# Spreading gate values over experts: one-hot tiles from three engines, compares with a row in PSUM, up products in five pieces

## The chip, the core and the metric

The kernel runs on one core of a Trainium2 chip, as one program. The metric is the device time of an execution in microseconds. The core has TensorE for matrix products (into PSUM), VectorE, ScalarE and GpSimd for elementwise work, and SyncE, which here issues the weight loads. In the profile they are called PE (with PEld for its weight loads), DVE, ACT, POOL and SP. Each engine works off its own queue in order; they meet by semaphores.

## What is computed

The reference chains three transformer blocks on 256 tokens of width 1024 in fp32. The change lies in the last part of the third block, a feed-forward layer with 16384 experts of which every token uses 8 x 16:

```python
def peer_ffn(xn, w_q, keys1, keys2, u_tab, v_tab):
    q = (xt @ w_q).reshape(T, PEER_HEADS, PEER_QDIM)
    s1 = jnp.einsum('thd,hkd->thk', q[..., :half], keys1)
    s2 = jnp.einsum('thd,hkd->thk', q[..., half:], keys2)
    v1, i1 = lax.top_k(s1, PEER_TOPK)
    v2, i2 = lax.top_k(s2, PEER_TOPK)
    ...
    sv, pos = lax.top_k(cand, PEER_TOPK)
    eidx = jnp.take_along_axis(cidx, pos, axis=-1)      # i1 * 128 + i2
    gw = jax.nn.softmax(sv, axis=-1)
    ...
    u = jnp.take(u_tab, ec, axis=0)
    act = jnp.einsum('td,thkd->thk', xc, u)
    hact = jax.nn.gelu(act, approximate=False) * gc
    return jnp.einsum('thk,thkd->td', hact, jnp.take(v_tab, ec, axis=0))
```

## The kernel before

The kernel gathers nothing. It computes the up product of every expert for every token, multiplies by a gate value that is zero where the token does not use the expert, and takes all down products. Expert number i1 x 128 + i2 is row i1 of tile f = i2, so there are 128 tiles of 128 experts.

**Weights.** All weights come as one stream of slots of 128 x 1024 fp32 into a ring of four (loads issued by SyncE). Most slots are split into a high half (fp32r) and the remainder, the low half, so that three products high x high, high x low, low x high give nearly fp32 results. `Splitter` does this: ScalarE casts the high half (L473, semaphore `w_hi`) once the slot is loaded and a pair buffer is free; VectorE subtracts it to get the low half (L476, `w_lo`), waiting for `w_hi` of that slot. SyncE loads the next slot into the ring's place when `w_lo` has been counted up. In the 24 tiles ahead of the stage below, GpSimd makes the low halves, since VectorE is busy with the top-16 selections.

**The spread of gate values** is the stage of the change. For each token the 128 picks lie on the partitions: `selT[:, 0]` is i1, `selT[:, 1]` is i2, `selT[:, 2]` the gate value, one column per token. A product of two one-hot tiles of 128 x 128, `oh1` (gate value where the column number equals i1) and `oh2` (1 where it equals i2), spreads the gate values of one token over all 16384 experts. Four tokens make a group; there are 64 groups, and the one-hot tiles are double buffered. In group n:

- VectorE makes four `oh1` tiles (L2760: two operands per partition, equal and multiply) and the `oh2` tiles of tokens 0 and 1 (L2763: one operand), by comparing the row `iota` in SBUF. It does so for group n + 2 behind the multiply of group n (`onehots`).
- ScalarE makes the `oh2` tiles of tokens 2 and 3 as relu(1 - |i2 - iota|): two distances (L2037) and one rectifier over 256 columns (L2040).
- TensorE takes the four products of a group into bank n % 4 of PSUM (L1800, 8 instructions in the trace, as each fp32 product has two passes).
- VectorE multiplies the first 24 experts of each row into activations that are there already (L2775, `w_mul`); behind it ScalarE copies the other 104 columns to SBUF (L2049, `w_out`).

**Up products in between.** In the same stage twelve more up products are taken, one in every five groups: behind group 4 of each five TensorE takes all 24 products of one tile (`pe_peer_up`, L505). ScalarE casts a high half behind its one-hot work of group 2, and VectorE makes the low half behind its one-hots in the loop's turn 3:

```python
                if n + 2 < SEQ // 4:
                    onehot(n + 2)
                if n % 5 == 1 and n > 5:
                    early(NA + n // 5 - 1)
                if n % 5 == 2 and n // 5 < NB:
                    split.to(o + NA + 3 + n // 5)
```

These are ScalarE's lines in the loop over n; `early` is the gelu of an up product. The order is written out by hand: every engine's queue is its block in the program. Three pair buffers hold split slots, so a slot is split two up products ahead of its use.

Of the kernel before, what the change touches and what calls it, by code (L numbers as in the profile page):

```python
# [27 lines left out]
ACT = mybir.ActivationFunctionType  # L28
# [352 lines left out]
def build(nc, wstream, rows, mixrow, cols, diag, consts, relb, keys, x_tok, xT_in, memT_in, ws, out, tbuf):  # L381
    ctx = ExitStack()
    with ctx:
# [137 lines left out]
        def hold(slot):  # L521


            held.append(slot)
# [252 lines left out]
        def pe_peer_up(pe, f, i=0, step=0):  # L777

            s = STAGES["peer"]
            pe.wait_ge(S("hid_act"), H0 + f - 1 + step * i)  # L780
            slot = s.slot + peer_up(f)
            w = weights(pe, slot, i)
            for k in range(KD):
                x_part(pe, k)
                products(pe, psum[:, 4 + f % 2, 0:SEQ], part(w, slice(k * P, (k + 1) * P)),
                         [xpair[:, a, k, :] for a in (0, 1)], k == 0, k == KD - 1,
                         "hid_done" if k == KD - 1 else None)
            hold(slot)
# [606 lines left out]
        ohd = small[:, 768:1024].rearrange("p (b i) -> p b i", b=2)  # L1395
# [83 lines left out]
        def _(pool):  # L1479
# [57 lines left out]
            split.to(split.at + NA + 2)  # L1537


        @block.tensor  # L1540
        def _(pe):
# [252 lines left out]
            for n in range(SEQ // 4):  # L1794
                pe.wait_ge(S("oh_ready"), n + 1)
                pe.wait_ge(S("oh_act"), n + 1)
                if n >= 4:
                    pe.wait_ge(S("w_out"), n - 3)
# [6 lines left out]
                if n % 5 == 4 and n // 5 < NB:  # L1805
                    pe_peer_up(pe, NA + n // 5)
# [5 lines left out]
        def _(act):  # L1812
# [217 lines left out]
            def onehot(n):  # L2030
# [4 lines left out]
                for j in range(2):  # L2035
                    tok = n * 4 + 2 + j
                    ins = act.activation(ohd[:, j, :], iota, ACT.Abs, bias=selT[:, 1, tok:tok + 1], scale=-1.0)  # L2037
                ins.then_inc(S("oh_dist"), 1)
                act.wait_ge(S("oh_dist"), n + 1)
                act.activation(oh2[:, n % 2, 2:4, :], ohd, ACT.Relu, bias=ut[:, P - 1:P], scale=-1.0)\  # L2040
# [20 lines left out]
        def _(dve):  # L2061
# [690 lines left out]
            wait_tr(dve, Q["peer"] + 2)  # L2752

            def onehots(n):
# [3 lines left out]
                for j in range(4):  # L2758
                    tok = slice(n * 4 + j, n * 4 + j + 1)
                    ins = dve.tensor_scalar(oh1[:, n % 2, j, :], iota, selT[:, 0, tok], selT[:, 2, tok], ALU.is_equal,  # L2760
                                            ALU.mult)
                    if j < 2:
                        dve.tensor_scalar(oh2[:, n % 2, j, :], iota, selT[:, 1, tok], None, ALU.is_equal)  # L2763
# [4 lines left out]
            split.at = o + NA + 2  # L2768
# [3 lines left out]
            for n in range(SEQ // 4):  # L2772
# [6 lines left out]
                if n % 5 == 3 and n // 5 < NB:  # L2779
                    split.to(o + NA + 3 + n // 5)  # L2780
            dve.wait_ge(S("w_out"), SEQ // 4)
            dve_peer(dve, split)
# [38 lines left out]
```

## Time and profile before

| | us |
|---|---|
| median of three runs | 3336.26 |
| lowest, highest | 3334.61, 3341.1 |
| the profiled execution | 3330.96 |
| its span | 3329.2 |
| mean granted clock of TensorE (1 is 2.4 GHz) | 0.955 |
| TensorE busy | 3088.9 (93%) |
| VectorE busy | 2024.8 (61%) |
| ScalarE busy | 1333.9 (40%) |
| GpSimd busy | 83.4 (3%) |

The rows below come from the page of the profiled execution and from queries of its trace. In a timeline a row has its start, its duration, the engine, the line of the program, the operation, output <- input with shapes, and how many instructions it merges; brackets give the idle time of the engine ahead of it and what ended that. A wait for several semaphores is put down to one of them. Matmul ends are modelled, and spans on POOL are rough. The granted clock is 1.0 at 2.4 GHz and 0.5 at 1.2 GHz.

### The profile page before, as it was taken

How to read it: one execution, taken by the hardware profiler on the slowest of the kernel's cores; microseconds unless marked ns; L12 is line 12 of the kernel's file. 1: busy time of each engine (PE TensorE's matmuls, PEld its weight loads, DVE VectorE, ACT ScalarE, POOL GpSimd, SP SyncE). 2: the span in 40 equal slices, each digit the busy share in tenths (PEclk: the TensorE clock that was granted, in tenths of full speed). 3: DMA queues.
4: the chain of work that ended last, by engine and by line, in shares of the span. 5: the costliest groups of instructions: out<-in, count | busy, mean ns of one | idle time of the engine just before them, and what ended most of it. 6: DMA issues, size and time to landing. Idle time of an engine off the chain costs nothing.

```text
span 3329.2 us, 52333 instructions
## 1 busy us (share of the span) xinstructions
PE 3088.9 (93%) x19008; PEld 2713.1 (81%) x19008; DVE 2024.8 (61%) x3634; ACT 1333.9 (40%) x1954; POOL 83.4 (3%) x67
## 2 busy tenths in 40 slices
PE   8997889998999999999999989888998789999999
PEld 8986667798998798998798866876598778888887
DVE  5564462656557655557656644785289866676665
ACT  4432422444445334435344432333145854443343
POOL 0000000000000000000000000000024000000000
PEclk9999689999999999999999958998999999999999
DMA  7556134454655455555455503413443135555554
GB/s 248 184 165 196 57 118 166 133 184 169 214 184 182 171 187 172 192 186 178 151 184 178 198 18 135 137 34 133 158 145 128 52 127 189 189 188 175 182 181 145
DMA packets 141278, 525.80 MB, mean 158 GB/s; under 512 B 16154, under 2 KB 16154, under 8 KB 138320
## 3 DMA queue, kind: packets, MB, share of 16 engines
q1 hardware_dynamic: 134768, 490.79, 44.0%
q0 software_dynamic: 5520, 30.97, 2.8%
q8 instruction: 94, 1.54, 0.2%
q10 hardware_dynamic: 848, 2.10, 0.2%
q14 instruction: 48, 0.39, 0.0%
HBM read 520.65 MB, written 3.15 MB: 157 GB/s over the span
## 4 chain that ended last, share of the span: by engine, by line
PE 81%; DVE 13%; DMA 2%; issue 2%; ACT 1%; SPq 0%; ACTq 0%; DVEq 0%
PE psum L505 73%; DMA ring<-wstream 2%; PE psum L1655 2%; PE psum L1217 1%; DVE wpair L476 1%; DVE small L2760 1%; PE psum L1240 1%; DVE arena L2536 1%; PE psum L629 1%; PE psum L1800 1%; PE psum L1229 1%; PE psum L1640 0%; DVE hpair L2763 0%; DVE arena L2739 0%; DVE xpair L684 0%
## 5 line engine op out<-in xcount | busy, mean ns | idle before, releaser
L505 PEld LDWEIGHTS psum<-xpair,wpair 128*128 128x128 f32 x11712 | 1451.3, 194 | 91.1 <-DVE wpair L476 61.4
L505 PE MATMUL psum<-xpair,wpair 128*128 128x256 f32 x11712 | 1476.7, 286 | 50.3 <-DVE wpair L476 38.4
L476 DVE TENSOR_TENSOR wpair<-ring,wpair 128x1024 fp32r<-128x1024 f32 (+1 forms) x846 | 1024.3, 1220 | 775.9 <-ACT wpair L473 773.5
L473 ACT CAST wpair<-ring 128x1024 fp32r<-128x1024 f32 (+1 forms) x872 | 902.8, 1044 | 964.1 <-PE psum L505 832.6
L505 PE MATMUL psum<-wpair,hpair 128*128 128x512 f32 x3120 | 751.8, 392 | 7.7 <-DVE hpair L893 7.7
L505 PEld LDWEIGHTS psum<-wpair,hpair 128*128 128x128 f32 x3120 | 572.6, 189 | 120.4 <-issue 10.7
L505 PE MATMUL psum<-wpair,xpair 128*128 128x512 f32 (+3 forms) x1536 | 349.9, 389 | 16.1 <-DVE wpair L476 12.7
L505 PEld LDWEIGHTS psum<-wpair,xpair 128*128 128x128 f32 x1536 | 287.7, 193 | 76.7 <-DVE wpair L476 9.8
L868 ACT ACTIVATE small<-psum 128x256 f32<-128x256 f32 x132 | 50.7, 384 | 238.8 <-PE psum L505 238.8
L882 DVE TENSOR_TENSOR small<-small,psum 128x256 f32<-128x256 f32 x132 | 55.6, 421 | 143.5 <-ACT small L868 143.5
L904 ACT ACTIVATE small<-psum 128x256 f32<-128x256 f32 x92 | 35.4, 384 | 262.2 <-PE psum L505 262.2
L505 PE MATMUL psum<-ring,arena 128*128 128x512 f32 (+1 forms) x296 | 128.1, 594 | 2.3 <-ACT arena L641 2.0
L505 PEld LDWEIGHTS psum<-ring,arena 128*128 128x128 f32 x296 | 56.8, 193 | 71.5 <-issue 64.6
L893 DVE TENSOR_TENSOR hpair<-small,hpair 128x256 fp32r<-128x256 f32 x236 | 100.4, 425 | 8.1
L629 PE MATMUL psum<-kc,arena 128*128 128x128 f32 (+1 forms) x212 | 44.6, 377 | 63.3 <-DVE arena L641 14.5
L1800 PE MATMUL psum<-hpair,small 128*128 128x128 f32 x512 | 71.4, 289 | 30.3 <-DVE small L2760 29.1
L629 PEld LDWEIGHTS psum<-kc,arena 128*128 128x128 f32 (+1 forms) x212 | 34.9, 192 | 74.3 <-DVEq L2458 13.6
L1800 PEld LDWEIGHTS psum<-hpair,small 128*128 128x128 f32 x512 | 63.9, 199 | 36.9 <-DVE small L2760 34.0
L2760 DVE TENSOR_SCALAR small<-kc,small 128x128 f32<-128x128 f32 x256 | 81.8, 341 | 0.4 <-ACT small L641 0.4
L891 DVE CAST hpair<-small 128x256 fp32r<-128x256 f32 x236 | 69.4, 294 | 8.1
L476 POOL TENSOR_TENSOR wpair<-ring,wpair 128x1024 fp32r<-128x1024 f32 x26 | 62.5, 2409 | 172.5 <-DVE wpair L476 158.1
L954 DVE TENSOR_TENSOR small<-small,arena 128x256 f32<-128x256 f32 x92 | 60.9, 662 | 0.0
(315 smaller groups left out, 1810.1 us busy)
## 6 DMA issues: line engine op xcount, KB each, us to landing
ring<-wstream SPq DMA_DIRECT2D x934, 512.0 KB, 3.3
arena<-rows POOLq DMA_DIRECT2D x18, 1024.0 KB, 5.6
arena<-diag POOLq DMA_DIRECT2D x2, 1728.0 KB, 10.1
tbuf<-arena POOLq DMA_DIRECT2D x1, 2048.0 KB, 45.5
arena<-tbuf POOLq DMA_DIRECT2D x2, 1024.0 KB, 10.5
arena<-x_feat ACTq DMA_DIRECT2D x4, 256.0 KB, 8.7
res<-x_tok ACTq DMA_DIRECT2D x1, 1024.0 KB, 11.0
arena<-mem_feat POOLq DMA_DIRECT2D x1, 1024.0 KB, 5.1
```

The lines of the kernel that those rows point to most:

```text
L473: eng.copy(hi, raw).then_inc(S("w_hi"), 1)
L476: eng.tensor_tensor(wpair[:, 1, o % PAIRS, 0:w], raw, hi.bitcast(F32), ALU.subtract)\
L505: mm = pe.matmul(out_, a[i], b[j], start=start and n == 0, stop=stop_ and last)
L629: mm = pe.transpose(psum[0:r, 6 + q % 2, j * P:(j + 1) * P], src, ident)
L868: act.activation(gated(f0 + f), psum[:, 4 + (f0 + f) % 2, 0:SEQ], ACT.Silu).then_inc(S("hid_act"), 1)
L882: dve.tensor_tensor(whole(h), gated(h), psum[:, 4 + h % 2, SEQ:2 * SEQ], ALU.mult)\
L891: dve.tensor_copy(hpair[:, 0, h % 2, :], src).then_inc(S("hid_hi"), 1)
L893: dve.tensor_tensor(hpair[:, 1, h % 2, :], src, hpair[:, 0, h % 2, :].bitcast(F32), ALU.subtract)\
L954: dve.tensor_tensor(whole(h), gated(f), weight(f + step * i), ALU.mult).then_inc(S("hid_whole"), 1)
L1655: mm = pe.matmul(bank(st_out.tile + n, t), catT[:, WOUT_K[j], tt(t)], ws_[j][:, n * HALF:(n + 1) * HALF], start=(j == 0), stop=(j == KD - 1))
L1800: mm = pe.matmul(psum[:, n % 4, j * P:(j + 1) * P], oh1[:, n % 2, j, :], oh2[:, n % 2, j, :].bitcast(F32), start=True, stop=True)
L2760: ins = dve.tensor_scalar(oh1[:, n % 2, j, :], iota, selT[:, 0, tok], selT[:, 2, tok], ALU.is_equal, ALU.mult)
```

## The change

It touches only the spread of gate values.

- GpSimd makes the `oh2` tile of token 2 of each group (new loop, semaphore `oh_pool`), comparing `iota` in SBUF, and the low half of one slot behind its one-hot tiles of groups 3, 8, 13 and so on. TensorE waits for `oh_pool` too.
- ScalarE makes the `oh2` tile of token 3 alone: one distance, one rectifier over 128 columns.
- VectorE copies `iota` into bank 7 of PSUM once, and all of its compares read it there. It makes no low halves in this stage.
- TensorE takes the 24 up products in five pieces of 6, 6, 6, 3 and 3, one behind each group.

```diff
-        def pe_peer_up(pe, f, i=0, step=0):
+        def pe_peer_up(pe, f, i=0, step=0, ks=range(KD)):
             s = STAGES["peer"]
-            pe.wait_ge(S("hid_act"), H0 + f - 1 + step * i)
             slot = s.slot + peer_up(f)
-            w = weights(pe, slot, i)
-            for k in range(KD):
+            if ks[0] == 0:
+                pe.wait_ge(S("hid_act"), H0 + f - 1 + step * i)
+                weights(pe, slot, i)
+            w = [wpair[:, a, ORDER[slot][1] % PAIRS] for a in (0, 1)]
+            for k in ks:
...
-            hold(slot)
+            if ks[-1] == KD - 1:
+                hold(slot)
...
-        ohd = small[:, 768:1024].rearrange("p (b i) -> p b i", b=2)
+        ohd = small[:, 768:896]
+        iota_p = psum[:, 7, 0:P]
...
             split.to(split.at + NA + 2)
+            wait_tr(pool, Q["peer"] + 2)
+            for n in range(SEQ // 4):
+                if n >= 2:
+                    pool.wait_ge(S("w_done"), n - 1)
+                pool.tensor_scalar(oh2[:, n % 2, 2, :], iota, selT[:, 1, 4 * n + 2:4 * n + 3], None, ALU.is_equal)\
+                    .then_inc(S("oh_pool"), 1)
+                if n % 5 == 3 and n // 5 < NB:
+                    split.step()
...
                 pe.wait_ge(S("oh_act"), n + 1)
+                pe.wait_ge(S("oh_pool"), n + 1)
...
-                if n % 5 == 4 and n // 5 < NB:
-                    pe_peer_up(pe, NA + n // 5)
+                if n // 5 < NB:
+                    pe_peer_up(pe, NA + n // 5, ks=((0, 1), (2, 3), (4, 5), (6,), (7,))[n % 5])
...
-                for j in range(2):
-                    tok = n * 4 + 2 + j
-                    ins = act.activation(ohd[:, j, :], iota, ACT.Abs, bias=selT[:, 1, tok:tok + 1], scale=-1.0)
-                ins.then_inc(S("oh_dist"), 1)
+                tok = n * 4 + 3
+                act.activation(ohd, iota, ACT.Abs, bias=selT[:, 1, tok:tok + 1], scale=-1.0).then_inc(S("oh_dist"), 1)
                 act.wait_ge(S("oh_dist"), n + 1)
-                act.activation(oh2[:, n % 2, 2:4, :], ohd, ACT.Relu, bias=ut[:, P - 1:P], scale=-1.0)\
+                act.activation(oh2[:, n % 2, 3, :], ohd, ACT.Relu, bias=ut[:, P - 1:P], scale=-1.0)\
...
+            chain(copy(iota_p, iota))
...
-                    ins = dve.tensor_scalar(oh1[:, n % 2, j, :], iota, selT[:, 0, tok], selT[:, 2, tok], ALU.is_equal,
+                    ins = dve.tensor_scalar(oh1[:, n % 2, j, :], iota_p, selT[:, 0, tok], selT[:, 2, tok], ALU.is_equal,
                                             ALU.mult)
-                    if j < 2:
-                        dve.tensor_scalar(oh2[:, n % 2, j, :], iota, selT[:, 1, tok], None, ALU.is_equal)
+                    if j in (0, 1):
+                        dve.tensor_scalar(oh2[:, n % 2, j, :], iota_p, selT[:, 1, tok], None, ALU.is_equal)
...
-                if n % 5 == 3 and n // 5 < NB:
-                    split.to(o + NA + 3 + n // 5)
             dve.wait_ge(S("w_out"), SEQ // 4)
+            dve.wait_ge(S("w_lo"), o + N0 + 2)
+            split.at = o + N0 + 2
```

GpSimd's queue, from its last load of constants on, before the change (L476 are the low halves of the 24 tiles ahead of the stage; brackets name the semaphores that an instruction waits for):

```order
L1533 DMA arena<-keys 128x2048 [waits y_normed]
L476 ISA
L476 TENSOR_TENSOR wpair<-ring,wpair 128x1024 [waits w_hi,w_lo]
L476 TENSOR_TENSOR wpair<-ring,wpair 128x1024 [waits w_hi] x25
L383 UNCONDITIONAL_BRANCH
```

And now (L1546 are its one-hot tiles, the first four those of groups 0 to 3):

```order
L476 TENSOR_TENSOR wpair<-ring,wpair 128x1024 [waits w_hi] x25
L1546 TENSOR_SCALAR hpair<-kc,small 128x128 [waits tr_out1,tr_out0]
L1546 TENSOR_SCALAR hpair<-kc,small 128x128
L1546 TENSOR_SCALAR hpair<-kc,small 128x128 [waits w_done] x2
L476 TENSOR_TENSOR wpair<-ring,wpair 128x1024 [waits w_hi]
L1546 TENSOR_SCALAR hpair<-kc,small 128x128 [waits w_done] x5
```

Behind the one-hot tile of group 3 stands a low half, which waits for a high half; behind it the tiles of groups 4 to 8, and so on, twelve times.

TensorE's queue at the start of the stage, before the change (L629 are the transposes of the picks, L1800 the products of the spread, L505 the up products; x20 are five groups):

```order
L505 MATMUL psum<-xpair,wpair 128x256 x576
L629 MATMUL psum<-kc,arena 128x128 x6
L1800 MATMUL psum<-hpair,small 128x128 x20
L505 MATMUL psum<-xpair,wpair 128x256 x24
L1800 MATMUL psum<-hpair,small 128x128 x20
```

And now, where L1813 is the line of the spread:

```order
L505 MATMUL psum<-xpair,wpair 128x256 x576
L629 MATMUL psum<-kc,arena 128x128 x6
L1813 MATMUL psum<-hpair,small 128x128 x4
L505 MATMUL psum<-xpair,wpair 128x256 x6
L1813 MATMUL psum<-hpair,small 128x128 x4
L505 MATMUL psum<-xpair,wpair 128x256 x6
L1813 MATMUL psum<-hpair,small 128x128 x4
L505 MATMUL psum<-xpair,wpair 128x256 x6
L1813 MATMUL psum<-hpair,small 128x128 x4
L505 MATMUL psum<-xpair,wpair 128x256 x3
L1813 MATMUL psum<-hpair,small 128x128 x4
L505 MATMUL psum<-xpair,wpair 128x256 x3
```

The 24 up products that stood in one run behind five groups stand behind each group in pieces.

## Rows read from the trace of the kernel before

**Rows 1.** The stage's window: busy PE, PEld, DVE, ACT, POOL; clock, DMA share, GB/s.

```profile
2556.00:2690.00 134.00, 104.00 (x801) 97.55 (x801) 116.36 (x459) 113.66 (x279) 0.00 (x0) 0.97 0.14 48
```

**Rows 2.** Waits in the stage: who waited for whom, us in total, times, longest.

```profile
PE psum L1800 <- DVE small L2760: 29.1, 36, 2.5
...
DVE arena L2775 <- PE psum L1800: 17.0, 15, 1.7
```

**Rows 3.** Timeline of one round of five groups; starts in us.

```profile
2590.39 0.25 DVE L2775 TENSOR_TENSOR arena<-arena,psum 128x96 f32<-128x96 f32 x1 [1.17 <-PE psum L1800]
...
2590.68 0.51 ACT L2049 COPY arena<-psum 128x416 f32<-128x416 f32 x1 [1.21 <-DVE arena L2775]
...
2591.08 0.69 ACT L2037 ACTIVATE small<-kc,small 128x128 f32<-128x128 f32 x2
...
2591.80 0.51 ACT L2040 ACTIVATE hpair<-small,kc 128x256 fp32r<-128x256 f32 x1
2591.98 0.24 DVE L2775 TENSOR_TENSOR arena<-arena,psum 128x96 f32<-128x96 f32 x1
...
2592.41 1.13 PE L1800 MATMUL psum<-hpair,small 128*128 128x128 f32 x8 [1.17 <-DVE small L2760]
...
2595.59 1.03 ACT L473 CAST wpair<-ring 128x1024 fp32r<-128x1024 f32 x1
...
2595.79 1.13 PE L1800 MATMUL psum<-hpair,small 128*128 128x128 f32 x8 [0.67 <-DVE small L2760]
...
2596.67 3.12 PE L505 MATMUL psum<-xpair,wpair 128*128 128x256 f32 x24
2596.75 1.22 DVE L476 TENSOR_TENSOR wpair<-ring,wpair 128x1024 fp32r<-128x1024 f32 x1
...
2599.63 1.95 PE L1800 MATMUL psum<-hpair,small 128*128 128x128 f32 x16
2600.72 0.25 DVE L2775 TENSOR_TENSOR arena<-arena,psum 128x96 f32<-128x96 f32 x1 [1.17 <-PE psum L1800]
...
2607.01 3.11 PE L505 MATMUL psum<-xpair,wpair 128*128 128x256 f32 x24
```

**Rows 4.** Timeline ahead of the stage: a cast on ScalarE, the low half on GpSimd.

```profile
2499.43 1.04 ACT L473 CAST wpair<-ring 128x1024 fp32r<-128x1024 f32 x1
...
2500.55 2.40 POOL L476 TENSOR_TENSOR wpair<-ring,wpair 128x1024 fp32r<-128x1024 f32 x1 [0.46 <-ACT wpair L473]
```

**Rows 5.** Groups of instructions in the stage: busy us, mean ns of one, idle before.

```profile
L2760 DVE TENSOR_SCALAR small<-kc,small 128x128 f32<-128x128 f32 x255 | 81.5, 341 | 0.0
...
L2037 ACT ACTIVATE small<-kc,small 128x128 f32<-128x128 f32 x127 | 44.2, 398 | 0.0
...
L2763 DVE TENSOR_SCALAR hpair<-kc,small 128x128 fp32r<-128x128 f32 x128 | 35.8, 280 | 0.0
...
L2040 ACT ACTIVATE hpair<-small,kc 128x256 fp32r<-128x256 f32 x64 | 32.5, 508 | 2.1
```

**Rows 6.** A group of VectorE over the whole span: input in PSUM, one operand per partition.

```profile
L2570 DVE TENSOR_SCALAR arena<-psum,arena 128x128 f32<-128x128 f32 x32 | 11.0, 342 | 0.0
```

**Rows 7.** Two casts of VectorE, SBUF to SBUF, at 2518.2 and 2520.3 us.

```profile
L2719 DVE CAST arena<-arena 128x256 f32<-128x256 uint32 x1 | 2.2, 2194 | 0.0
...
L2720 DVE CAST arena<-arena 128x256 f32<-128x256 uint32 x1 | 0.3, 280 | 0.0
```

**Rows 8.** GpSimd's smallest instruction, groups over the whole span.

```profile
L2813 POOL MEMSET const-float32-0.0<- 128x1 f32 x1 | 0.1, 103 | 0.3 <-issue 0.3
```

**Rows 9.** Windows of 1 us elsewhere, columns as in rows 1.

```profile
546.00:547.00 1.00, 0.55 (x6) 0.31 (x3) 1.00 (x2) 1.00 (x2) 0.00 (x0) 1.00 0.92 287
...
550.00:551.00 1.00, 0.72 (x4) 0.75 (x5) 1.00 (x3) 0.00 (x0) 0.00 (x0) 0.73 0.87 258
...
553.00:554.00 1.00, 1.00 (x7) 1.00 (x6) 0.00 (x0) 0.00 (x0) 0.00 (x0) 0.56 0.21 86
```

**Rows 10.** Timeline: a group of the spread while the granted clock was 0.5.

```profile
2657.78 2.04 PE L1800 MATMUL psum<-hpair,small 128*128 128x128 f32 x8 [0.20 <-issue]
```

More of the change, by code:

```diff
@@ L2767, in _ @@
             dve.wait_ge(S("w_lo"), o + NA + 2)
-            split.at = o + NA + 2
             onehots(0)
```

## The prediction

> **What bounds the kernel now.** The change touches one stage, the spread of gate values: 64 groups of four tokens between about 2557 and 2690 us, under 5% of the span, so I read only that stretch. First its window [rows 1]: of 134.0 us TensorE is busy 104.0, VectorE 116.4, ScalarE 113.7, GpSimd 0. No engine is full, so the engines take turns. The waits of the stretch [rows 2] show where: TensorE waits 29 us for one-hot tiles, and VectorE in turn waits 17 us for TensorE. Then the timeline of one round [rows 3]. I call a round five groups (0 to 4) with one up product: here the up products begin at 2596.67 and 2607.01, so a round takes 10.34 us, and 12 rounds and four groups make the stage.
>
> Inside the round VectorE sets the pace while it isn't held: its multiplies L2775 start at 2590.39 and 2591.98, 1.59 us for a multiply and six compares. Once a round it also does the low half of a weight slot (L476, 1.22 us), and once it stands 1.17 us, because the up product (24 products, 3.12 us) keeps TensorE from the next group. The waits name VectorE for the one-hots throughout; the times say that ScalarE is as late: its rectifier L2040 ends at 2592.31 (2591.80 + 0.51) and the products start at 2592.41. Both feed the same group, at nearly the same pace.
>
> **The change part by part.**
>
> *Up products in five pieces.* The 24 products stand as 6, 6, 6, 3 and 3 behind groups 0 to 4. Their time stays; the 1.17 us in which VectorE stood goes. Late next is VectorE's own pace. By itself this is worth up to 1.2 us a round.
>
> *Low halves from VectorE to GpSimd.* VectorE is rid of 12 x 1.22 us. On GpSimd the same instruction took 2.40 us in the stretch before, 0.08 us after the cast that it needs (2499.43 + 1.04, then 2500.55) [rows 4]. The loads that SyncE issues behind it are released a few us later; a slot that is split in one round is used two rounds on, so two rounds, some 20 us, cover the load.
>
> *Compares from a row in PSUM.* VectorE keeps six compares a group. From SBUF the one with two per-partition operands takes 0.341 us and the one with one 0.280 [rows 5]. An instruction of the same kind and size with one such operand that reads PSUM takes 0.342 [rows 6]. So a PSUM source costs 0.062 us more. For two operands no row shows a PSUM source; I add the same 0.062. Reading PSUM as cheaply as SBUF is the lower bound. A group then takes 1.59 + 6 x 0.062 = 1.965 us on VectorE; with the rounding of the timeline I calculate with 1.97. What PSUM buys is peace with GpSimd: a cast of 256 elements from SBUF to SBUF took 2.194 us while GpSimd worked and 0.280 while it did not [rows 7]. The Trainium skill ("VectorE: DVE Perf Modes", the section on the TRN2 errata) gives a fixed 58 cycles from SBUF and 120 from PSUM, with the doubled rate in SBUF alone; by that, an estimate, a PSUM compare costs 0.131 us more and not 0.062. The rows here show half of it, so I keep theirs; what the page's figure would give stands among the rivals.
>
> *A one-hot tile from ScalarE to GpSimd.* ScalarE makes one distance instead of two and rectifies 128 columns instead of 256. GpSimd's price for a compare of 128 elements has no row. Upper end: 2.40 us, as long as its 1024-element instruction; lower end: 0.10, its smallest fill [rows 8]. I take 0.40: an eighth of 2.40 is 0.30, plus that 0.10. The Trainium skill ("GPSIMD Engine Reference", section 3.1) has one-input work at 1.03 cycles an element against 2.6 for two; by it, an estimate, 128 elements need 0.11 us and the dispatch, and the sum would be some 3 us lower.
>
> *The new wait.* This is what decides. GpSimd's queue is: one-hots of groups 0 to 3, then the low half, then the one-hot of group 4. The low half waits for the high half, and ScalarE makes that (L473) only behind its copy of group 2 and its one-hot of group 4. Before, that cast ran from 2595.59 to 2596.62 while group 4 had started at 2595.79 [rows 3]: it was needed by nobody but VectorE, behind that. Now group 4 itself stands behind it. Counted from VectorE's multiply of group 2:
>
> - copy starts 0.29 later (2590.39 to 2590.68), the distance 0.40 after that (2591.08);
> - one distance takes 0.40 (398 ns) [rows 5], and 0.03 passes to the rectifier: 0.43;
> - rectifier with 128 columns: 0.508 less the 0.110 by which it exceeds a 128-column distance, less 0.10 of overlap: 0.30;
> - cast 1.03; start of GpSimd 0.08, low half 2.40; one-hot 0.40; start of the products 0.10.
>
> Together 5.43 us until group 4 starts. Its multiply follows 1.09 later (2599.63 to 2600.72 in rows 3), at 6.52. Three groups on VectorE, 3 x 1.97 = 5.91, lead to the next round's multiply of group 2. A round: 12.43 us, 2.09 more than now. VectorE, ScalarE and, behind them, TensorE stand meanwhile. Twelve rounds: +25.1. The last four groups make two more sets of compares (+0.8), and the copy of the row into PSUM stands once ahead of the first compare (+0.3). Sum +26.2.
>
> *The clock.* Group 3 starts 0.10 behind the multiply of group 2, takes 0.98, its piece 0.36; then TensorE idles from 1.44 to 5.43, 4.0 us each round. Now its idles in a running round are of the size of 1.17 us [rows 3]. In the rows of the granted clock an idle of 3.7 us (546.55 to 550.28) was followed by the lower level, 1.2 GHz, until 553.9 [rows 9]; two others of 3.1 to 3.2 us (at 278 and 2384 us) ended alike, and those of 2.2 to 3.0 us sometimes did. At that level a group's products take 2.04 us instead of 1.13 [rows 3, 10], 0.91 more, and group 4 is on the path. Twelve times 0.91 less the one such case already in the stage: +10.0. Lower end 0, upper end one more us a round.
>
> Sum: 26.2 + 10.0 = +36.2 us. The profiled execution took 3330.96 us (span 3329.2), which would become 3367.2. It lies 5.3 us under the median of the three runs, 3336.26; on that the forecast is 3372.5, say **3373 us**.
>
> **The rivals.**
>
> 1. *The clock holds* at 2.4 GHz through the idles: +26.2, 3363. For it: idles under 3 us often did no harm. Against: no idle of 3.1 us or more in the trace left it up. 17%.
> 2. *The other side: GpSimd's work hides.* If the high half were ready when GpSimd has made the one-hot of group 3, that is by the multiply of group 0 and not after that of group 2, its 2.40 us would fall into the time from the end of group 1, which frees the tile for group 3, to the start of group 4: three groups less one group's products, 3 x 1.97 - 1.1 = 4.8 us, in which 0.40 + 2.48 + 0.40 have room. Then VectorE alone paces: 5 x 1.97 = 9.85 a round, -0.49 x 12 + 1.1 = -4.8, 3332; with PSUM compares at the SBUF price 5 x 1.59 = 7.95, -2.39 x 12, 3308. Against: ScalarE's cast stands behind its copy of group 2, which waits for that multiply, and nothing moves it. 8%.
> 3. *PSUM compares as cheap as SBUF ones*: a round is 6.52 + 3 x 1.59 = 11.29, so +11.4 for 12 rounds and 0.3, with the clock's 10.0 a time of 3358. Against: the 0.062 us in two kinds of rows. 7%.
> 4. *PSUM compares twice as dear* as I have them: 0.40 us more in each of 36 groups on the path, 3387. (That is about the page's fixed cost above; the row of one operand speaks against it.) 5%.
> 5. *GpSimd's compare is long.* Each 0.1 us costs 1.2 us; from about 1.9 us on it paces every group, and at 2.40 a round is some 16.2 us and the time some 3410. Nothing but the missing row speaks for it. 8%.
>
> **How the numbers follow.** The forecast, with GpSimd's compare between 0.1 and 1.0 us, holds 3370 to 3380 and 55%. From 3346 (rival 3 with the clock up is 3348) to 3392 (forecast with the compare at 1.0 and most of the clock's upper end, or rival 4) lie the forecast and rivals 1, 3 and 4; left out are rival 2 and the worse part of rival 5, some 16%, and a few per cent of the unforeseen. A measurement of this kernel can tell about 0.2%, 6.7 us. Slower by more: everything but rival 2 and a little of the unforeseen, 90%; rival 2 divides into faster 5% and same 3%, to which 2% of the unforeseen come.
>
> **What would show it.** In the profile after: rounds of 12 to 14 us in place of 10.34; GpSimd's low half starting right behind ScalarE's cast and its next one-hot right behind the low half; TensorE idle about 4 us before every fifth group, with the one-hot tile of GpSimd as the releaser; a granted clock under 1.0 in those rounds; VectorE's compares 0.34 and 0.40 us long; no wait of a multiply behind up products. Wrong if the low half starts long after its cast was done (rival 2), if VectorE's compares read 0.28 and 0.34 (rival 3), or if the idles before group 4 are under 2 us.

## The result and the profile after

| | before | after |
|---|---|---|
| median, us | 3335.44 | 3376.77 |
| lowest, highest | 3332.34, 3341.1 | 3371.87, 3381.23 |
| the profiled execution | 3330.96 | 3381.23 |
| mean granted clock | 0.955 | 0.943 |
| stage: first to last multiply of VectorE | 2559.53 to 2689.15 = 129.6 | 2567.75 to 2737.10 = 169.4 |

The changed kernel is slower: the ratio of the medians is 1.0126, with a 95% interval of 1.0112 to 1.014. The forecast was 3373 us, with a range from 3346 to 3392. The profiled execution grew by 50.3 us. Of that, 39.7 lie in the stage, 8.2 ahead of its first multiply, where the two kernels differ only in the first one-hot tiles and the copy of the row, and the rest around it. The four executions after differ by 9 us among themselves; the profiled one is the longest, while the profiled one before is 1.4 us under the lowest of its four. I therefore judge the steps by the stage and the whole by the medians.

The window of the stage answers to [rows 1]: us, then busy PE, PEld, DVE, ACT, POOL with their counts, granted clock, DMA share, GB/s.

```profile
2556.00:2730.00 174.00, 117.18 (x775) 113.79 (x776) 127.65 (x435) 86.40 (x206) 64.65 (x74) 0.79 0.12 38
```

No engine is busy three quarters of the time (VectorE 127.65 of 174), and the granted clock fell from 0.97 to 0.79. The waits of the stage answer to [rows 2] (engine, line, releaser; us in total, times, longest):

```profile
PE psum L1813 <- POOL hpair L1546: 48.8, 12, 4.1
POOL wpair L476 <- ACT wpair L473: 46.7, 12, 4.0
DVE arena L2786 <- PE psum L1813: 44.5, 26, 3.8
```

Three waits of 44 to 49 us, two of them twelve times some 4 us, stand behind one another: VectorE's multiply waits for TensorE, TensorE for a one-hot tile of GpSimd, GpSimd's low half for ScalarE's cast. The timeline of one round shows them in order, and answers to [rows 3] (start, duration, engine, line; in brackets the idle time ahead and what ended it). In the changed kernel L2786 is the multiply, L2060 ScalarE's copy, L2049 and L2051 its distance and rectifier, L473 its cast, L476 GpSimd's low half, L1546 its one-hot tile, L1813 the products of the spread.

```profile
2615.61 2.34 POOL L476 TENSOR_TENSOR wpair<-ring,wpair 128x1024 fp32r<-128x1024 f32 x1 [4.00 <-ACT wpair L473]
...
2626.37 0.24 DVE L2786 TENSOR_TENSOR arena<-arena,psum 128x96 f32<-128x96 f32 x1
...
2626.65 0.51 ACT L2060 COPY arena<-psum 128x416 f32<-128x416 f32 x1 [0.45 <-DVE arena L2786]
...
2627.05 0.40 ACT L2049 ACTIVATE small<-kc,small 128x128 f32<-128x128 f32 x1
...
2627.48 0.40 ACT L2051 ACTIVATE hpair<-small,kc 128x128 fp32r<-128x128 f32 x1
...
2627.79 1.03 ACT L473 CAST wpair<-ring 128x1024 fp32r<-128x1024 f32 x1
...
2628.90 2.34 POOL L476 TENSOR_TENSOR wpair<-ring,wpair 128x1024 fp32r<-128x1024 f32 x1 [3.84 <-ACT wpair L473]
...
2631.22 1.18 POOL L1546 TENSOR_SCALAR hpair<-kc,small 128x128 fp32r<-128x128 f32 x2
...
2632.08 2.05 PE L1813 MATMUL psum<-hpair,small 128*128 128x128 f32 x8 [4.06 <-POOL hpair L1546]
...
2634.17 0.25 DVE L2786 TENSOR_TENSOR arena<-arena,psum 128x96 f32<-128x96 f32 x1 [3.81 <-PE psum L1813]
...
2642.97 2.34 POOL L476 TENSOR_TENSOR wpair<-ring,wpair 128x1024 fp32r<-128x1024 f32 x1 [4.01 <-ACT wpair L473]
...
2646.15 1.29 PE L1813 MATMUL psum<-hpair,small 128*128 128x128 f32 x8 [4.06 <-POOL hpair L1546]
...
2647.88 1.91 PE L1813 MATMUL psum<-hpair,small 128*128 128x128 f32 x8
```

Read it from the multiply of group 2 at 2626.37: the cast follows in ScalarE's queue at 2627.79, the low half 0.08 us after the cast, the one-hot of group 4 behind the low half, and group 4 starts at 2632.08, 5.71 us after that multiply. The low halves at 2615.61, 2628.90 and 2642.97 mark the rounds: 13.29 and 14.07 us. Eleven rounds between the first (2574.2) and the last (2724.2) have a mean of 13.64, against 10.34 before. Group 4 took 2.05 us in the first of the two rounds and 1.29 in the second, where the group behind it took 1.91. The clock in windows of 1 us says why (columns as in the window above; the first three rows are from the one round, the others from the next):

```profile
2630.00:2631.00 1.00, 0.00 (x0) 0.00 (x0) 0.36 (x2) 0.00 (x0) 1.00 (x1) 0.50 0.00 0
...
2632.00:2633.00 1.00, 0.92 (x4) 0.95 (x5) 0.00 (x0) 0.00 (x0) 0.40 (x1) 0.50 0.53 119
...
2636.00:2637.00 1.00, 1.00 (x8) 1.00 (x7) 0.70 (x3) 0.20 (x1) 0.42 (x1) 0.63 0.08 16
...
2646.00:2647.00 1.00, 0.85 (x7) 0.88 (x8) 0.00 (x0) 0.00 (x0) 0.47 (x1) 0.99 0.62 106
2647.00:2648.00 1.00, 1.00 (x7) 1.00 (x6) 0.52 (x3) 0.23 (x1) 0.46 (x1) 0.50 0.89 352
...
2650.00:2651.00 1.00, 1.00 (x10) 1.00 (x9) 1.00 (x5) 0.85 (x3) 0.49 (x1) 0.81 0.00 0
```

TensorE stood 4.06 us in both rounds. In the one the clock was at 1.2 GHz within the idle and until 2636; in the other it fell only at 2647, when group 4 was nearly done. It came back in the windows of 2636 and 2650. Last the groups of instructions in the stage, as in [rows 5] (busy us, mean ns of one, idle before):

```profile
L2772 DVE TENSOR_SCALAR small<-psum,small 128x128 f32<-128x128 f32 x256 | 97.2, 400 | 0.0
...
L2775 DVE TENSOR_SCALAR hpair<-psum,small 128x128 fp32r<-128x128 f32 x128 | 43.5, 339 | 0.0
L1546 POOL TENSOR_SCALAR hpair<-kc,small 128x128 fp32r<-128x128 f32 x64 | 38.2, 601 | 67.4 <-PE psum L1813 58.2 <-ACT small L641 9.2
L476 POOL TENSOR_TENSOR wpair<-ring,wpair 128x1024 fp32r<-128x1024 f32 x12 | 28.1, 2342 | 46.7 <-ACT wpair L473 46.7
```

Compares that read PSUM take 400 and 339 ns, where those from SBUF took 341 and 280. GpSimd's one-hot tile, which no row of before showed, takes 601 ns.

### The profile page after: what moved, and what is told of

It reads as the page before. It is cut to its first block, busy times and chain, and to the rows that moved or that the text cites. A ratio compares the mean times of both kernels' runs of the same rounds, so it can differ in the third digit from the quotient of the medians.

```text
span 3378.5 us, 52396 instructions
## 1 busy us (share of the span) xinstructions
PE 3114.5 (92%) x19008; PEld 2740.2 (81%) x19008; DVE 2035.1 (60%) x3623; ACT 1310.7 (39%) x1890; POOL 149.5 (4%) x143
## 4 chain that ended last, share of the span: by engine, by line
PE 80%; DVE 13%; DMA 2%; issue 2%; ACT 2%; POOL 1%; SPq 0%; ACTq 0%; DVEq 0%
PE psum L505 71%; DMA ring<-wstream 2%; PE psum L1667 2%; PE psum L1220 1%; PE psum L1813 1%; DVE wpair L476 1%; PE psum L1243 1%; DVE arena L2547 1%; PE psum L629 1%; DVE small L2772 1%; POOL wpair L476 1%; PE psum L1232 1%; ACT wpair L473 1%; PE psum L1652 0%; DVE arena L2750 0%
## 5 line engine op out<-in xcount | busy, mean ns | idle before, releaser
L505 PE MATMUL psum<-xpair,wpair 128*128 128x256 f32 x11712 | 1493.5, 287 | 52.2 <-DVE wpair L476 39.0
L505 PEld LDWEIGHTS psum<-xpair,wpair 128*128 128x128 f32 x11712 | 1459.5, 195 | 92.5 <-DVE wpair L476 60.8
L476 DVE TENSOR_TENSOR wpair<-ring,wpair 128x1024 fp32r<-128x1024 f32 (+1 forms) x834 | 1009.1, 1219 | 782.6 <-ACT wpair L473 780.2
L473 ACT CAST wpair<-ring 128x1024 fp32r<-128x1024 f32 (+1 forms) x872 | 902.7, 1044 | 970.0 <-PE psum L505 836.8
L505 PE MATMUL psum<-wpair,hpair 128*128 128x512 f32 x3120 | 753.2, 392 | 7.7 <-DVE hpair L896 7.7
L505 PEld LDWEIGHTS psum<-wpair,hpair 128*128 128x128 f32 x3120 | 573.6, 189 | 120.8 <-issue 10.7
L505 PE MATMUL psum<-wpair,xpair 128*128 128x512 f32 (+3 forms) x1536 | 356.9, 394 | 15.7 <-DVE wpair L476 12.3
L505 PEld LDWEIGHTS psum<-wpair,xpair 128*128 128x128 f32 x1536 | 293.6, 198 | 77.4 <-DVE wpair L476 9.6
L1813 PE MATMUL psum<-hpair,small 128*128 128x128 f32 x512 | 87.2, 325 | 53.6 <-POOL hpair L1546 48.8
L505 PE MATMUL psum<-ring,arena 128*128 128x512 f32 (+1 forms) x296 | 128.2, 594 | 2.8 <-ACT arena L641 2.0
L1813 PEld LDWEIGHTS psum<-hpair,small 128*128 128x128 f32 x512 | 79.0, 235 | 57.5 <-issue 54.4
L505 PEld LDWEIGHTS psum<-ring,arena 128*128 128x128 f32 x296 | 56.8, 193 | 71.9 <-issue 64.7
L629 PE MATMUL psum<-kc,arena 128*128 128x128 f32 (+1 forms) x212 | 44.5, 377 | 63.2 <-DVE arena L641 14.5
L476 POOL TENSOR_TENSOR wpair<-ring,wpair 128x1024 fp32r<-128x1024 f32 x38 | 90.6, 2387 | 218.8 <-DVE wpair L476 157.8
L2772 DVE TENSOR_SCALAR small<-psum,small 128x128 f32<-128x128 f32 x256 | 97.2, 400 | 0.0
L629 PEld LDWEIGHTS psum<-kc,arena 128*128 128x128 f32 (+1 forms) x212 | 35.0, 192 | 74.1 <-DVEq L2469 13.6
L1500 POOL DMA_DIRECT2D arena<-rows x18 | 9.6, 533 | 1358.6 <-DVEq L1079 1180.1
```

What stands on the lines that cost most here:

```text
L473: eng.copy(hi, raw).then_inc(S("w_hi"), 1)
L476: eng.tensor_tensor(wpair[:, 1, o % PAIRS, 0:w], raw, hi.bitcast(F32), ALU.subtract)\
L505: mm = pe.matmul(out_, a[i], b[j], start=start and n == 0, stop=stop_ and last)
L629: mm = pe.transpose(psum[0:r, 6 + q % 2, j * P:(j + 1) * P], src, ident)
L1813: mm = pe.matmul(psum[:, n % 4, j * P:(j + 1) * P], oh1[:, n % 2, j, :], oh2[:, n % 2, j, :].bitcast(F32), start=True, stop=True)
L2772: ins = dve.tensor_scalar(oh1[:, n % 2, j, :], iota_p, selT[:, 0, tok], selT[:, 2, tok], ALU.is_equal, ALU.mult)
```

## The experiments

Every kernel below was profiled, so the stage (first to last multiply) can be compared at once; the text then goes through them. The kernel before ran beside each of them, and each ratio is to those executions. A round is the mean distance of five groups in a running stage.

| kernel | stage, us | round, us | median, us | ratio to before, 95% |
|---|---|---|---|---|
| before | 129.6 | 10.34 | 3334.57 to 3336.0 | |
| after | 169.4 | 13.64 | 3376.77 | 1.0112 to 1.014 |
| low half two groups later | 122.7 | 9.75 | 3331.34 | 0.9972 to 1.0004 |
| cast two groups earlier | 122.7 | 9.77 | 3333.54 | 0.9972 to 1.0015 |
| filler products in the idle | 159.1 | 12.82 | 3368.26 | 1.0075 to 1.0138 |
| pieces alone | 115.0 | 9.13 | 3319.92 | 0.9948 to 0.998 |
| up product whole | 209.2 | 17.0 | 3415.58 | 1.0206 to 1.0263 |
| row in SBUF | 168.3 | 13.0 to 14.0 | 3381.11 | 1.0114 to 1.0176 |
| row in SBUF, low half later | 127.4 | 10.10 | 3339.15 | 0.9997 to 1.0029 |
| low halves on VectorE | 136.3 | 10.92 | 3348.24 | 1.0014 to 1.005 |
| two tiles on GpSimd, low halves on VectorE | 107.5 | 8.53 | 3313.98 | 0.9919 to 0.996 |

### The low half two groups later

```diff
-                if n % 5 == 3 and n // 5 < NB:
+                if n % 5 == 0 and n > 0:
                     split.step()
```

> The changed kernel, but GpSimd makes each low half two groups later: behind its one-hot tile of group 0 of the next five (groups 5, 10, 15 ...) and not behind that of group 3. ScalarE's cast has then long been done. Theory A (the cost is the chain through GpSimd's queue: multiply of group 2, copy, distance, rectifier, cast, low half, one-hot of group 4): the low half starts right behind a one-hot and not behind a cast, TensorE's idles of about 4 us once a round vanish, VectorE alone sets the pace with 5 x 1.97 = 9.85 us a round instead of 13.64, and the time is about 46 us under the changed kernel and 5 us under the kernel before, some 3331 us. Rival B (GpSimd's instructions beside VectorE's, or compares with a row in PSUM, cost the time by themselves wherever the low half stands): rounds stay above 12 us and the time at or above 3360. If the low half itself delays the next one-hot by up to 2 us once a round, it is between: about 3345.

Measured: 3331.34 us, a ratio of 0.9988 to before (0.9972 to 1.0004), and rounds of 9.75 us. Theory A gave 3331 and 9.85. The timeline of this kernel, GpSimd, TensorE and VectorE around one low half:

```profile
2594.68 0.60 POOL L1546 TENSOR_SCALAR hpair<-kc,small 128x128 fp32r<-128x128 f32 x1 [1.36 <-PE psum L1813]
...
2595.09 0.40 DVE L2786 TENSOR_TENSOR arena<-arena,psum 128x96 f32<-128x96 f32 x1
...
2595.82 2.36 POOL L476 TENSOR_TENSOR wpair<-ring,wpair 128x1024 fp32r<-128x1024 f32 x1 [0.54 <-ACT wpair L473]
...
2597.04 0.41 DVE L2786 TENSOR_TENSOR arena<-arena,psum 128x96 f32<-128x96 f32 x1
...
2597.34 1.16 PE L1813 MATMUL psum<-hpair,small 128*128 128x128 f32 x8 [0.44 <-DVE small L2772]
```

The same 2.36 us of GpSimd now run beside the groups: the multiplies before and behind the start of the low half are 1.95 us apart, VectorE's own pace, and TensorE waits 0.44 us, for VectorE. The granted clock of the stretch from 2565 to 2670 is 1.00. So neither GpSimd's work nor the compares from PSUM cost the 40 us by themselves; rival B falls.

### The cast two groups earlier

GpSimd's queue stays as the change has it; only ScalarE's cast moves.

```diff
-                if n % 5 == 2 and n // 5 < NB:
+                if n % 5 == 0 and n // 5 < NB:
                     split.to(o + NA + 3 + n // 5)
```

> The changed kernel with GpSimd's queue as it is, but ScalarE makes its cast of the high half two groups earlier, behind its one-hot work of group 0 of each five and not of group 2. This is the rival of the prediction in which GpSimd's work hides, made true. Theory A (the low half costs the time only because its high half comes late): the low half starts right behind the one-hot of group 3, 0.1 us after the multiply of group 1 at the latest 0.7 us after it, group 4's one-hot is there about 3.7 us after that multiply, when VectorE's own compares need 4.05; VectorE paces with some 9.8 us a round, and the time is that of the kernel with the late low half, some 3331, 46 us under the changed kernel. Rival B (the low half ahead of group 4's one-hot is late in any case): an idle of 1 us and more before group 4 stays, rounds of 11 us and more, above 3345.

Measured: 3333.54 us, 0.9993 of before, and a stage of 122.69 us, the same to the hundredth as with the later low half. Two different edits that share one thing, a high half that is ready when GpSimd turns to it, take away the same 46.7 us. GpSimd idles 0.54 us ahead of the low half, and the one-hot tile of group 4 (the first of the two in the second row) is done at 2602.93 + 0.60, 2.95 us after the low half began:

```profile
2600.58 2.37 POOL L476 TENSOR_TENSOR wpair<-ring,wpair 128x1024 fp32r<-128x1024 f32 x1 [0.54 <-ACT wpair L473]
2602.93 1.18 POOL L1546 TENSOR_SCALAR hpair<-kc,small 128x128 fp32r<-128x128 f32 x2
```

### Filler products in the idle

The 26 products are no part of what the kernel computes.

```diff
                     pe_peer_up(pe, NA + n // 5, ks=((0, 1), (2, 3), (4, 5), (6,), (7,))[n % 5])
+                    if n % 5 == 3:
+                        for k in range(26):
+                            pe.matmul(psum[:, 6, 0:SEQ], xpair[:, 0, k % KD, 0:P], xpair[:, 0, k % KD, :], start=True,
+                                      stop=True)
```

> The changed kernel with 26 more products of 128 x 256, which are no part of the result, behind TensorE's piece of group 3 in each of the twelve rounds; they go into a bank of PSUM that nothing reads, and fill some 3 us of the 4 us that TensorE stands idle there. Theory A (the granted clock falls because of that idle, and the products of group 4, on the path, then take 2.05 us instead of 1.13): the clock stays near 1.0 through the rounds, a round is 0.9 us shorter (about 12.75), and the time some 11 us under the changed kernel's, near 3366, although TensorE has more to do. Rival B (the lower clock costs nothing on the path): the time is the changed kernel's or up to 5 us longer.

Measured: 3368.26 us; against the changed kernel 8.5 us less by the medians and 10.2 less by the stages, although TensorE does 3.3 us more in each round. The timeline (L1822 are the fillers, L2790 the multiplies, L2064, L2053 and L2055 ScalarE's work) and the window of the stage:

```profile
2593.76 0.27 DVE L2790 TENSOR_TENSOR arena<-arena,psum 128x96 f32<-128x96 f32 x1
...
2595.28 3.27 PE L1822 MATMUL psum<-xpair 128*128 128x256 f32 x26
...
2596.32 2.40 POOL L476 TENSOR_TENSOR wpair<-ring,wpair 128x1024 fp32r<-128x1024 f32 x1 [4.46 <-ACT wpair L473]
...
2599.56 1.13 PE L1813 MATMUL psum<-hpair,small 128*128 128x128 f32 x8 [1.01 <-POOL hpair L1546]
...
2600.73 0.25 DVE L2790 TENSOR_TENSOR arena<-arena,psum 128x96 f32<-128x96 f32 x1 [2.94 <-PE psum L1813]
```

```profile
2564.00:2724.00 160.00, 140.70 (x1105) 131.06 (x1104) 122.98 (x436) 89.04 (x212) 65.52 (x74) 1.00 0.12 41
```

The clock stays at 1.00 and group 4 takes 1.13 us, with the chain as long as before. A round is 12.82 us in place of 13.64. This kernel separates the two terms of the sum: 12 x (12.82 - 10.34) = 29.8 us for the chain, and 12 x 0.82 = 9.8 for the clock.

### The pieces alone

The kernel before, with the change's edits of `pe_peer_up` and its call and nothing else.

> The kernel before with the up products in five pieces of 6, 6, 6, 3 and 3 alone. Theory A (the pieces take away the 1.17 us in which VectorE stands once a round, and nothing takes its place): a round of 9.2 to 9.3 us instead of 10.34, 12 to 14 us under the kernel before, about 3322. Rival B (ScalarE, which is as late as VectorE, sets the pace then): rounds stay above 10 us, and the time is within 5 us of the kernel before.

Measured: 3319.92 us, 0.9964 of before (0.9948 to 0.998). The multiplies of one round, five groups apart:

```profile
2596.56 0.26 DVE L2778 TENSOR_TENSOR arena<-arena,psum 128x96 f32<-128x96 f32 x1
...
2602.96 0.26 DVE L2778 TENSOR_TENSOR arena<-arena,psum 128x96 f32<-128x96 f32 x1
...
2605.68 0.26 DVE L2778 TENSOR_TENSOR arena<-arena,psum 128x96 f32<-128x96 f32 x1
```

From 2596.56 to 2605.68 is a round of 9.12 us, the 2.72 at its end holding VectorE's low half. The brackets of [rows 3], in which VectorE stood 1.17 us, are gone. ScalarE is 111 of 115 us busy here, but holds nothing up; rival B falls.

### The up product whole

```diff
-                if n // 5 < NB:
-                    pe_peer_up(pe, NA + n // 5, ks=((0, 1), (2, 3), (4, 5), (6,), (7,))[n % 5])
+                if n % 5 == 4 and n // 5 < NB:
+                    pe_peer_up(pe, NA + n // 5)
```

> The changed kernel with the up product whole, 24 products behind group 4 of each five, as before the change. Theory A (the pieces fill time in which TensorE waits in this kernel too; whole, the 3.1 us stand on the path between group 4 and group 0, of which VectorE's compares cover some 1 us, and at the lower clock they take longer): a round of 15.5 to 16.2 us instead of 13.64, some 22 to 30 us over the changed kernel, about 3402. Rival B (TensorE waits for GpSimd whatever its own order is): the same time as the changed kernel within 5 us.

Measured: 3415.58 us and rounds of 17.0, 38.8 us over the changed kernel. Theory A had the sign, but was short by some 9 us of its upper end in the stage (3.3 us a round against at most 2.6):

```profile
2607.59 2.05 PE L1813 MATMUL psum<-hpair,small 128*128 128x128 f32 x8 [3.90 <-POOL hpair L1546]
2609.29 4.63 PE L505 MATMUL psum<-xpair,wpair 128*128 128x256 f32 x24
2613.76 1.95 PE L1813 MATMUL psum<-hpair,small 128*128 128x128 f32 x16
```

The 24 products took 4.63 us instead of 3.12, most of them at the lower clock (0.50 from 2609 to 2612, 1.00 from 2613 on), and all of it lies between group 4 and group 0. So the pieces are worth more in the changed kernel (39.8 us of stage) than in the kernel before (14.6).

### The row in SBUF

```diff
-        iota_p = psum[:, 7, 0:P]
+        iota_p = iota
...
-            chain(copy(iota_p, iota))
```

> The changed kernel, but VectorE's compares read the row in SBUF again, beside GpSimd's work. Theory A (the two engines don't disturb each other in these compares; a PSUM source costs 0.06 us a compare, and three groups' compares a round are on the path): VectorE's compares take 0.34 and 0.28 us, a round is 3 x 6 x 0.06 = 1.1 us shorter, and the time is some 13 us under the changed kernel's, 3363. Rival B (VectorE's compares from SBUF wait for GpSimd's instructions, as a cast did with 2.19 us in place of 0.28 in the stretch ahead): compares beside GpSimd's low half are up to 2.4 us long, the mean rises above 0.40, and the time is the changed kernel's or longer.

Measured: 3381.11 us, and a stage 1.1 us shorter than the changed kernel's. The time is what rival B gave, but its mechanism is only half of it. The timeline where the low half starts:

```profile
2606.11 0.28 DVE L2774 TENSOR_SCALAR hpair<-kc,small 128x128 fp32r<-128x128 f32 x1
2606.18 2.42 POOL L476 TENSOR_TENSOR wpair<-ring,wpair 128x1024 fp32r<-128x1024 f32 x1 [3.49 <-ACT wpair L473]
2606.31 2.71 DVE L2771 TENSOR_SCALAR small<-kc,small 128x128 f32<-128x128 f32 x2
...
2608.58 1.17 POOL L1546 TENSOR_SCALAR hpair<-kc,small 128x128 fp32r<-128x128 f32 x2
```

A pair of compares that elsewhere takes 0.60 us takes 2.71: it begins 0.13 us after the low half does and ends 0.42 us after the low half's end. That fits the rule of the Trainium skill ("SBUF — State Buffer", "Who interferes with whom") that, where VectorE uses the ports that it shares with GpSimd, the second of the two engines waits until the first has finished its whole instruction. But the hold costs nothing here: VectorE would have stood for group 4 all the same, and its tiles are done before GpSimd's. That the 13 us of theory A didn't come has another reason. It put three groups' compares a round on the path, at a saving of 0.36 us a group. Behind group 4 TensorE is at its lower clock: the multiply of group 0 follows group 4's 2.34 to 2.36 us later in nine of the twelve rounds of either kernel, that of group 1 follows about 2 us behind that, so of the three groups only group 2 became shorter, 1.60 us instead of 1.96. And the lower clock met group 4 in nine of twelve rounds (6.28 us between the multiplies of groups 3 and 4, against 5.36 in the other three), in the changed kernel in six. Neither theory had a word on the phase in which the clock falls.

### The row in SBUF, and the low half later

Both edits above together.

> The changed kernel with the low half on GpSimd two groups later and VectorE's compares from the row in SBUF (both earlier edits together): nothing but VectorE's own pace is left on the path, so what the row in PSUM buys and costs can be read. Theory A (a compare from SBUF that meets GpSimd's low half is held until that ends, 2.71 us for a pair instead of 0.60, and no other compare is held, so the row in PSUM saves one stall of some 2.0 to 2.3 us a round and costs 5 x 0.35): a round is 5 x 1.60 + 2.1 = 10.1 us against 9.75 with the row in PSUM, and the time is some 4 us over that kernel's, about 3335. Rival B (the hold vanishes where VectorE isn't standing anyway): rounds of 8.2 to 8.5 us, some 3312.

Measured: 3339.15 us, 1.0013 of before, and rounds of 10.10, as theory A has it. Off the chain, the hold costs:

```profile
2595.37 0.33 DVE L2771 TENSOR_SCALAR small<-kc,small 128x128 f32<-128x128 f32 x1
...
2595.82 2.71 DVE L2771 TENSOR_SCALAR small<-kc,small 128x128 f32<-128x128 f32 x2
2598.46 0.24 DVE L2785 TENSOR_TENSOR arena<-arena,psum 128x96 f32<-128x96 f32 x1
```

Four groups of a round are 1.60 us apart and the fifth 3.71. The row in PSUM takes this stall away (2.1 us a round) and puts 5 x 0.35 in its place: 9.75 against 10.10. It buys 4.7 us of stage, in the kernel where the low half isn't on the path.

### The low halves back on VectorE

```diff
                     .then_inc(S("oh_pool"), 1)
-                if n % 5 == 3 and n // 5 < NB:
-                    split.step()
...
                     onehots(n + 2)
+                if n % 5 == 3 and n // 5 < NB:
+                    split.to(o + NA + 3 + n // 5)
```

> The changed kernel with its low halves back on VectorE, behind its one-hots in turn 3 of each five; GpSimd makes its one-hot tiles alone. Theory A (only the low half in GpSimd's queue made the chain, GpSimd's one-hot of 0.60 us is hidden): no idle of 4 us on TensorE, the clock at 1.0, VectorE paces with 5 x 1.95 + 1.22 = 10.97 us a round; against 13.64 that is 32 us less, against the kernel before 0.6 a round more, some 3342 to 3344. Rival B (GpSimd's one-hot is late by itself for every group): rounds of 12 us and more, above 3358.

Measured: 3348.24 us and rounds of 10.92. The stage is 6.7 us longer than before, as theory A has it (0.6 a round); the median is 4 us above its bound, and the interval (1.0014 to 1.005, or 5 to 17 us) holds both. Four groups of a round are 1.96 us apart and the fifth 3.09, with the low half of 1.22 us; TensorE waits for VectorE alone. GpSimd's one-hot tile by itself costs nothing. Against the pieces alone, this kernel's stage is 21.3 us longer: 1.79 us a round, of which five times 0.35 us of compares from PSUM make 1.75. GpSimd's only work here is its one-hot tiles, which take 602 ns as in the changed kernel.

### Two tiles on GpSimd, no row in PSUM, low halves on VectorE

To the edits of the last kernel and the row in SBUF comes:

```diff
-                pool.tensor_scalar(oh2[:, n % 2, 2, :], iota, selT[:, 1, 4 * n + 2:4 * n + 3], None, ALU.is_equal)\
-                    .then_inc(S("oh_pool"), 1)
+                for j in (1, 2):
+                    ins = pool.tensor_scalar(oh2[:, n % 2, j, :], iota, selT[:, 1, 4 * n + j:4 * n + j + 1], None,
+                                             ALU.is_equal)
+                ins.then_inc(S("oh_pool"), 1)
...
-                    if j in (0, 1):
+                    if j == 0:
                         dve.tensor_scalar(oh2[:, n % 2, j, :], iota_p, selT[:, 1, tok], None, ALU.is_equal)
```

> What the runs point to: pieces as in the change, no row in PSUM, low halves on VectorE, and GpSimd makes the one-hot tiles of tokens 1 and 2 (two of 0.60 us a group), ScalarE that of token 3, VectorE four and the one of token 0. Theory A (GpSimd's compares, with one input, neither hold VectorE's compares from SBUF nor are late; VectorE needs 5 x 1.34 + 1.22 = 7.9 us a round, ScalarE some 7.9, TensorE 5 x 1.0 + 3.1 = 8.1 and some waits): rounds of 8.2 to 8.6 us instead of 10.37, stage 20 to 26 us shorter than before, about 3311. Rival B (two compares on GpSimd and their semaphores, 1.20 + 0.25 + 0.25 us behind the products that free the tile, set the pace): rounds near 9.1 us, as with the pieces alone, about 3320. Rival C (VectorE's low half or compares are held by GpSimd's one-hots): rounds above 9.5 us.

Measured: 3313.98 us, 0.9939 of before (0.9919 to 0.996), the shortest median of all; its interval overlaps that of the pieces alone, but its stage is 7.5 us shorter than theirs. What each of its edits adds was not measured apart. Groups of the stage:

```profile
L1547 POOL TENSOR_SCALAR hpair<-kc,small 128x128 fp32r<-128x128 f32 x128 | 98.9, 787 | 20.5 <-PE psum L1813 10.0 <-ACT small L641 9.2
L2771 DVE TENSOR_SCALAR small<-kc,small 128x128 f32<-128x128 f32 x256 | 76.4, 340 | 0.4 <-ACT small L641 0.4
```

VectorE's compares with two operands keep their 340 ns beside GpSimd's, and those with one have a mean of 310 in place of 280. It is GpSimd's that become longer, 787 ns in place of 601. Twelve of its 128 take 1.83 us, one a round, and each begins 0.05 us ahead of VectorE's low half of 1.22 us:

```profile
2599.70 1.83 POOL L1547 TENSOR_SCALAR hpair<-kc,small 128x128 fp32r<-128x128 f32 x1
...
2599.75 1.22 DVE L476 TENSOR_TENSOR wpair<-ring,wpair 128x1024 fp32r<-128x1024 f32 x1
```

The other 116 lie between 0.60 and 0.73 us, with a mean of 0.68. A round is 8.53 us, within theory A's bounds, 1.8 less than before.

## Why the prediction was right

**The new wait** is the cause, as the prediction put it. Three runs take it away in three ways (the low half later, the cast earlier, the low half on VectorE), and each leaves VectorE's own pace. The path was counted as 5.43 us from the multiply of group 2 to the start of group 4; the timeline after has 5.71, and the filler run, at full clock, 2593.76 to 2599.56 = 5.80. Two terms were too small. GpSimd's compare took 0.60 us, not the 0.40 that I took between 0.10 and 2.40; that is 2.4 us over twelve rounds. TensorE started 0.26 us after it (2631.22 + 0.60 to 2632.08), not 0.10: 1.9 us. The low half was 0.06 shorter than the row of before. The round at full clock is 12.82 us, forecast 12.43.

**The compares from PSUM** cost 0.059 us more in both kinds, forecast 0.062, and a group 1.95 to 1.97, forecast 1.97. Rivals 3 and 4 fall with that. By the figure of the Trainium skill ("VectorE: DVE Perf Modes", the TRN2 errata and, for the rate, "Mode 2×_2P — use both read ports for one tensor") it would have been 0.131, an estimate, half of it from fixed cycles and half from a rate that is doubled in SBUF alone; the measurement shows about one half of it. Rival 4 called the whole of it the fixed cost, which is only its first half.

**GpSimd's compare by the Trainium skill.** The Trainium skill ("GPSIMD Engine Reference", section 3.1) led to an estimate of 0.11 us and the dispatch for 128 elements. The trace has 0.601, so the rate alone didn't price so small an instruction. The sum by it would have been some 3 us lower, where the measured compare puts it 2.4 higher.

**The clock** cost 9.8 us by the filler run, forecast 10.0, but the agreement is partly luck. I had group 4 at the lower clock in every round and everything else at the upper. In fact six of the twelve rounds have group 4 slow (14.07 us, 1.25 over the 12.82); the other six have it nearly at full clock and the next group slow (13.29, 0.47 over), and the mean of the two kinds happens to be close to what I had.

**The pieces** take away the 1.17 us stall, worth 1.2 us a round: 10.34 to 9.13 in the run with the pieces alone. The prediction then counted them at nothing, since the new path takes their place. That is right for the sum, but it left unsaid that without them the changed kernel would be 39 us slower still.

**The sum.** Without the 0.3 for the copy of the row, which stands ahead of the first multiply, the forecast for the stage was 25.1 + 10.0 + 0.8 = 35.9 us; measured are 39.7. The path is 12 x (12.82 - 12.43) = 4.7 over, of which the two short terms are 4.3; the clock is 0.2 under, and for the last groups 39.7 - 29.8 - 9.8 leaves 0.1 in place of 0.8. The medians differ by 41.3, the forecast's 36.2 with the median of before as it was then gave 3372.5.

**The rivals.** The clock didn't hold (1). GpSimd's work doesn't hide in the changed kernel (2), but the run with the earlier cast makes just that rival true and gives 3334 us where it said 3332: its condition, a high half that is ready by the multiply of group 0, was the right one. GpSimd's compare was not long enough to pace the groups (5).

## To carry to other kernels

Before a long instruction goes into the queue of a lightly used engine, ahead of work that others need each turn, look up when its input is ready there; moved by two turns, the same 2.4 us cost nothing, and where they stood they cost 40. A change that carries several parts should be timed part by part: here the pieces alone gain 0.4%, and the compares from PSUM cost more stage than that (some 21 us against 14.6). Behind the one wait the row hardly shows (without it the stage is 1.1 us shorter), while the pieces keep the changed kernel from being 39.8 us of stage slower still. And ask again for a part that was meant to protect another once that one is gone: the last kernel has neither the low halves on GpSimd nor the row in PSUM, and the shortest round. No run takes the row away from the kernel with the low halves on VectorE alone.

## What was not expected of the hardware

- The hold between VectorE and GpSimd goes both ways. GpSimd's low half, with two inputs, holds a compare from SBUF for its whole 2.4 us. GpSimd's one-hot tile, with one input, hardly lengthened a compare in the last kernel (340 ns as before, and 310 in place of 280), but was itself held there: twelve tiles take 1.83 us, the usual 0.60 and the 1.22 of VectorE's low half, and they make 0.12 of the 0.19 us by which the mean grew. The rest is spread over the other tiles (0.68 in place of 0.60). Whether the kind of instruction or the order in which the two begin decides who stands was not separated.
- The same idle of 4.06 us let the clock fall at 2630 in one round and at 2647, behind the idle, in the next, and the two kinds of round mostly alternate. What sets the phase stays open.
- In the kernel with the later low half, where VectorE never stands, the recorded durations of its compares grow to a mean of 596 and 534 ns, while the groups follow each other every 1.95 us as with 400 and 339:

```profile
L2772 DVE TENSOR_SCALAR small<-psum,small 128x128 f32<-128x128 f32 x256 | 119.3, 596 | 0.0
L2775 DVE TENSOR_SCALAR hpair<-psum,small 128x128 fp32r<-128x128 f32 x128 | 66.5, 534 | 0.0
```

  The records overlap; the distance of starts is the price, not the mean of a group.
- The first multiply of the stage starts anywhere between 2550.22 and 2568.26 us in the eleven traces, though the kernels differ ahead of it in the first one-hot tiles and the row's copy alone. Differences of a few microseconds are read from the stage, not from the whole.
